# A two-layer streaming encoder step: VectorE work of the delta-rule stage placed elsewhere in its queue

## The edit

The operands of the next group are made in three parts, behind the chain steps of the slots that hold the updates of levels 1, 2 and 3. The scaling of the sample states by their decay goes from the update of level 1 of the sample tile to behind the loop. The inversion of the prompt's spreads goes ahead of the sample's centring, and the prompt's normalisation ahead of the sample's inversion; TensorE's transposes of the prompt's reciprocals move accordingly, and the output chunks around them are divided anew. The tables of step numbers follow the new order.

```diff
+                def operands(p, parts=(0, 1, 2)):
+                    if 0 in parts:
+                        dve.wait_ge(sem("exps_ready"), l * len(PAIRS) + p + 1)
...
+                    if 0 in parts:
+                        V.tensor_tensor(BK[:, 0, :, 0:w], EN, BA[:, :, ts], ALU.mult)
+                        V.tensor_tensor(BK[:, 1, :, 0:w], EN, K_[:, :, ts], ALU.mult)
+                    if 1 in parts:
+                        V.tensor_tensor(ARS[p][:, :, 0, :], EPP, KK[:, :, ts], ALU.mult)
+                        V.tensor_tensor(ARS[p][:, :, 1, :], EP, R_[:, :, ts], ALU.mult)
+                    if 2 not in parts:
+                        return
                     if p < 2:
...
-                    if v == 1 and p + 1 < len(PAIRS):
-                        operands(p + 1)
-                    if p == 2 and v == 1:
-                        dve.wait_ge(sem("state_rhs_in"), nth(l, "state_rhs_in"))
-                        V.tensor_tensor(STC, STC, PCX[:].rearrange("p g b -> p b g").unsqueeze(3).broadcast_to([P, NSTR, GC, HD]), ALU.mult)
...
                     for t, c, part in steps:
                         chain(t, c, part)
+                    v, update = divmod(k - len(PAIRS[p]), 2)
+                    if p + 1 < len(PAIRS) and update and 1 <= v <= 3:
+                        operands(p + 1, (v - 1,))
 
                 dve.wait_ge(sem("rhs_in"), (l + 1) * (CHUNKS + 1))
                 V.tensor_tensor(RH[:], PS[:, 0, 0:G], mv_rows(PT), ALU.add).then_inc(sem("rhs_ready"), 1)
+                dve.wait_ge(sem("state_rhs_in"), nth(l, "state_rhs_in"))
+                V.tensor_tensor(STC, STC, PCX[:].rearrange("p g b -> p b g").unsqueeze(3).broadcast_to([P, NSTR, GC, HD]), ALU.mult)
...
                 V.tensor_tensor(CSP[:, :, PARTS[0]], CSP[:, :, PARTS[0]], GA[:, :, PARTS[0]], ALU.mult)
+                dve.wait_ge(sem("var_root"), nth(l, "var_root"))
+                invert(slice(0, PT * NH)).then_inc(sem("inverse_rows"), 1)
                 dve.wait_ge(sem("sample_mean_in"), nth(l, "sample_mean_in"))
...
                 fence().then_inc(sem("sample_states"), 1)
-                dve.wait_ge(sem("var_root"), nth(l, "var_root"))
-                invert(slice(0, PT * NH)).then_inc(sem("inverse_rows"), 1)
+                dve.wait_ge(sem("inverse_spread"), nth(l, "inverse_spread"))
+                normed(PARTS[0], SPREADS[0]).then_inc(sem("yr_ready"), 1)
                 dve.wait_ge(sem("sample_var_root"), nth(l, "sample_var_root"))
                 invert(slice(PT * NH, TT * NH)).then_inc(sem("sample_inverse_rows"), 1)
-                dve.wait_ge(sem("inverse_spread"), nth(l, "inverse_spread"))
-                normed(PARTS[0], SPREADS[0]).then_inc(sem("yr_ready"), 1)
...
                 end.then_inc(sem("sample_delta"), 1)
-                out_chunks(0, others[3:])
+                pe.wait_ge(sem("inverse_rows"), nth(l, "inverse_rows"))
+                for g in range(GC):
+                    for i in range(PT):
+                        end = turn(PS[:, 4 + g, i * P:(i + 1) * P], INV_ROWS[:, i * G + g * P:i * G + (g + 1) * P])
+                end.then_inc(sem("inverse_spread"), 1)
+                out_chunks(0, others[3:4])
...
                 end.then_inc(sem("sample_var_in"), 1)
+                out_chunks(0, others[4:])
                 pe.wait_ge(sem("sample_states"), nth(l, "sample_states"))
                 block_ready(b0 + 1)
-                out_chunks(1, others[:3])
-                pe.wait_ge(sem("inverse_rows"), nth(l, "inverse_rows"))
-                for g in range(GC):
-                    for i in range(PT):
-                        end = turn(PS[:, 4 + g, i * P:(i + 1) * P], INV_ROWS[:, i * G + g * P:i * G + (g + 1) * P])
-                end.then_inc(sem("inverse_spread"), 1)
+                out_chunks(1, others[:2])
                 pe.wait_ge(sem("sample_inverse_rows"), nth(l, "sample_inverse_rows"))
...
-                out_chunks(1, others[3:])
+                out_chunks(1, others[2:])
```

More of the change, by code:

```diff
@@ L150 @@
         "state_turned", "decay_in", "a_in", "gate_in", "kk_summed", "bonus_summed", "tails_turned", "v_turned", "pool_out", "k_turned",
-        "values_turned", "stateT_in", "state_rhs_in", "mean_in", "var_in", "sample_mean_in", "sample_var_in",
-        "inverse_spread", "sample_inverse_spread", "sample_state_in", "prompt_state_in"),
+        "values_turned", "stateT_in", "state_rhs_in", "mean_in", "var_in", "sample_mean_in", "inverse_spread",
+        "sample_var_in", "sample_inverse_spread", "sample_state_in", "prompt_state_in"),
     "scalar_steps": (
@@ L159 @@
         "tails_ready", "pool_in", "tails_out", "v_out", "masks_cast", "attn_split",
-        "centred", "sample_centred", "sample_states", "inverse_rows", "sample_inverse_rows", "yr_ready", "sample_yr_ready", "mixed"),
+        "centred", "inverse_rows", "sample_centred", "sample_states", "yr_ready", "sample_inverse_rows", "sample_yr_ready", "mixed"),
 }
@@ L1329, in _ @@
                 fence().then_inc(sem("masks_cast"), 1)
-                def operands(p):
-                    dve.wait_ge(sem("exps_ready"), l * len(PAIRS) + p + 1)
+                def operands(p, parts=(0, 1, 2)):
+                    if 0 in parts:
+                        dve.wait_ge(sem("exps_ready"), l * len(PAIRS) + p + 1)
                     w = len(PAIRS[p]) * P
```

## The computation

```python
def step(S, inp):
    r_t, w_t, k_t, v_t, kk_t, a_t = inp
    s_kk = jnp.einsum('bhvk,bhk->bhv', S, kk_t)
    S = (S * w_t[:, :, None, :] - s_kk[..., None] * (kk_t * a_t)[:, :, None, :]
         + v_t[..., None] * k_t[:, :, None, :])
    return S, jnp.einsum('bhvk,bhk->bhv', S, r_t)
...
mean = jnp.mean(y, axis=-1, keepdims=True)
var = jnp.mean(jnp.square(y - mean), axis=-1, keepdims=True)
y = ((y - mean) * lax.rsqrt(var + GN_EPS)).reshape(B, T, GROUP_W) * ln_w + ln_b
y = (y + bonus.reshape(B, T, GROUP_W)) * g
```

## The kernel as it stood

| | value |
|---|---|
| time, median of three | 2722.5 us |
| profiled execution, its own time | 2732.62 us |
| span of that execution | 2730.8 us |
| PE busy | 2649.0 us, 97% of the span |
| DVE busy | 986.2 us, 36% |
| ACT busy | 755.2 us, 28% |
| first layer's stretch from 718 to 840 us | PE 102.24 us busy of 122, granted clock 0.92 |
| second layer's stretch from 2060 to 2184 us | PE 104.21 us busy of 124, granted clock 0.92 |

### Profiler output for the unedited kernel

The page is one execution under the profiler, slowest core; times in us unless marked ns, Lnnn a source line. Parts: engine busy times, 40 slices in busy tenths (PEclk is TensorE's granted clock), DMA queues, the critical chain, the costliest instruction groups (busy, mean ns, idle before and its releaser), DMA issues.

```text
span 2730.8 us, 48570 instructions
## 1 busy us (share of the span) xinstructions
PE 2649.0 (97%) x21066; PEld 2587.9 (95%) x21066; DVE 986.2 (36%) x1489; ACT 755.2 (28%) x1078; POOL 892.0 (33%) x440
## 2 busy tenths in 40 slices
PE   8999999999889999999999999999998899999998
PEld 8999999998779999999999999999987899999998
DVE  6222201775654622210262221028656553222102
ACT  4222211422422422221242222124133142222211
POOL 5333333432111533333253333325312043333331
PEclk9999999999889999999999999999999999999999
DMA  4222222323002222222222222222230022222221
GB/s 119 70 76 77 68 77 64 91 61 108 16 3 70 63 69 77 73 71 76 71 73 69 77 75 70 75 72 77 68 94 16 10 63 85 69 77 72 75 71 68
DMA packets 356052, 188.38 MB, mean 69 GB/s; under 512 B 16330, under 2 KB 354086, under 8 KB 355912
## 3 DMA queue, kind: packets, MB, share of 16 engines
q1 hardware_dynamic: 355668, 186.25, 23.6%
q10 hardware_dynamic: 244, 0.08, 0.0%
HBM read 179.50 MB, written 6.80 MB: 68 GB/s over the span
## 4 chain that ended last, share of the span: by engine, by line
PE 89%; DVE 5%; DVEq 2%; ACT 1%; issue 1%; DMA 1%; ACTq 0%; SPq 0%; POOL 0%
PE ps L1521 26%; PE ps L1523 26%; PE ps L1522 25%; PE ps L1567 3%; PE ps L1510 1%; PE ps L2020 1%; DVE xT L1016 1%; PE ps L2036 1%; PE ps L2032 1%; DVE ps L1012 1%; DVE h_split L1036 1%; PE ps L1717 1%; DMA w_raw<-in_ffn_w_gate 1%; PE ps L1540 0%; ACT h_split L636 0%
## 5 line engine op out<-in xcount | busy, mean ns | idle before, releaser
L561 POOL TENSOR_TENSOR w_lo<-w_raw,w_hi 128x1024 fp32r<-128x1024 f32 (+1 forms) x330 | 783.6, 2376 | 1671.0 <-ACT w_hi L621 1669.9
L1521 PE MATMUL ps<-h_split,w_hi 128*128 128x384 f32 (+1 forms) x3520 | 1103.2, 313 | 10.8 <-DVEq L1496 5.0
L1523 PE MATMUL ps<-h_split,w_lo 128*128 128x384 f32 (+1 forms) x3520 | 1092.9, 310 | 0.0
L1522 PE MATMUL ps<-h_split,w_hi 128*128 128x384 f32 (+1 forms) x3520 | 1082.5, 308 | 0.0
L1521 PEld LDWEIGHTS ps<-h_split,w_hi 128*128 128x128 f32 x3520 | 661.0, 188 | 17.8 <-DVEq L1496 5.4
L1523 PEld LDWEIGHTS ps<-h_split,w_lo 128*128 128x128 f32 x3520 | 667.3, 190 | 0.0
L1522 PEld LDWEIGHTS ps<-h_split,w_hi 128*128 128x128 f32 x3520 | 662.6, 188 | 0.4
L621 ACT ACTIVATE w_hi<-w_raw 128x1024 fp32r<-128x1024 f32 (+1 forms) x330 | 342.8, 1040 | 821.1 <-DMA w_raw<-in_ffn_w_down 375.9
L1521 PE MATMUL ps<-hidden_split,w_hi 128*128 128x384 f32 (+1 forms) x1344 | 419.7, 312 | 0.0
L1523 PE MATMUL ps<-hidden_split,w_lo 128*128 128x384 f32 (+1 forms) x1344 | 416.6, 310 | 0.0
L1098 DVE TENSOR_TENSOR scratch<-ps,square_sums 128x640 f32<-128x640 f32 x176 | 144.4, 824 | 752.1 <-PE ps L1523 749.5
(11 more groups left out here) (320 smaller groups left out, 2003.8 us busy)
## 6 DMA issues: line engine op xcount, KB each, us to landing
w_raw<-in_ffn_w_gate SPq DMA_DIRECT2D x88, 512.0 KB, 3.8
w_raw<-in_ffn_w_up SPq DMA_DIRECT2D x88, 512.0 KB, 3.8
w_raw<-in_ffn_w_down SPq DMA_DIRECT2D x64, 448.0 KB, 3.6
w_raw<-in_w_in SPq DMA_DIRECT2D x42, 512.0 KB, 4.1
w_raw<-in_ffn_w_down SPq DMA_DIRECT2D x32, 512.0 KB, 3.8
w_raw<-in_w_out SPq DMA_DIRECT2D x16, 512.0 KB, 3.8
token_rows<-in_x_prompt SPq DMA_DIRECT2D x4, 512.0 KB, 5.5
k_cache<-in_cache_sb_k SPq DMA_DIRECT2D x2, 1024.0 KB, 5.7
```

Of the source, the lines that this page charges most:

```text
L561: nc.gpsimd.tensor_tensor(WLO[s][:, 0:n], RAW[s][:, 0:n], WHI[s][:, 0:n].bitcast(F32), ALU.subtract).then_inc(sem(f"lo_ready{s}"), 1)
L1521: MM(out, hi, mov[:, 0, cols], start=first, stop=False)
L1522: MM(out, hi, mov[:, 1, cols], start=False, stop=False)
L1523: return MM(out, lo, mov[:, 0, cols], start=False, stop=last)
```

## Timing with the edit

The kernel now needs 0.77% less time.

The kernel takes 2705.24 us after the change (median, 2704.17 to 2707.43) against 2723.45 us before: ratio 0.9923, 95% interval 0.9903 to 0.9942. A second comparison, with more executions, is among the experiments: 0.9931, 0.9917 to 0.9944, which is 18.8 us. The profiled execution's own time went from 2732.62 to 2707.43 us, its span from 2730.8 to 2705.5 us.

A forecast was written before the change was run, and what follows sets the result against it. In each layer's rule stage, TensorE and VectorE alternate and whichever holds the next small step back sets the end. 8.0 us of waits plus about 2 of clock make 10 us a layer, 20 for two: 2703 us, range 2694 to 2712.

The forecast's parts named there:

- four places per layer: Rule stage of each layer: four TensorE waits behind VectorE work that the change moves; 1.7, 3.1, 1.1 and 2.5 us.
- The operands ahead of level 1's update and ahead of the state: Next pair's operands in one piece: 1.7 us ahead of the inverse's update, 3.1 of 3.5 us for the state (L1439).
- The state scaling: About 1.1 us of the longest right-hand-side wait, 1.9 us; the 1.2 us scaling fits the 1.56 us hole behind the loop.
- The closing order: End of the rule stage, L1521: the late normalisation costs TensorE a wait of 2.5 us, forecast to be saved.
- The prompt's normalisation: Closing part: head reciprocals start when VectorE idles anyway, so the normalisation begins some 4 us earlier.
- The sample's last part: Last part of the sample's operands, about 2.2 us, meets a VectorE hole of 1.84 us and gives back some 0.4.
- the 2 us a layer that the clock was to give back: Matmuls taking 54 instead of 29 ns after the 3.1 us gap, for some 5 us; about 2 us back without it.
- 8.0 us of waits a layer: Sum of the forecast wait savings per layer: 1.7 + 3.1 + 1.1 + 2.5 - 0.4 us.
- The strongest way to end slower: Parts land ahead of chain steps, saving nothing; new half-rate stretch, 3 us a layer: 2728.5 us; slower by over 0.2%: 0.02.

## Looking back

### Why the prediction was right, and which step of it missed

The forecast was 2703 us, 20 us less than before, and 2705.24 us were measured, 18.2 us less. The main cause is the one that it named: TensorE waited in four places per layer for VectorE work that wasn't needed there, and the change moved this work into VectorE's idle time. The four stages lose 1.9, 3.2, 1.1 and 2.8 us at a like clock, 9.0 us a layer and 18 us for two. The changed kernel compared once more, over more executions, took 18.8 us less (ratio 0.9931, 0.9917 to 0.9944).

- The operands ahead of level 1's update and ahead of the state, forecast at 1.7 and 3.1 us from the waits: the first pair's stage went from 26.54 to 24.64 us and the second's from 34.00 to 30.8 us. With this part alone, the kernel took 12.0 us less (interval 7.9 to 15.8), the first two stages were those of the changed kernel, and the last two were those of before. The right mechanism and nearly the right size.
- The state scaling, forecast at 1.1 us: 1.14 us (24.28 to 23.14 us), when it moved alone, by the same stage of the kernel with only the closing order changed, both at clock 1.00.
- The closing order, forecast at 2.5 us: the stage went from 26.49 to 23.69 us at clock 1.00. The wait of 2.5 us is gone, and 0.3 us more. The prompt's normalisation starts 12.4 us into the stage instead of 17.4 (808.15 - 795.77 against 827.08 - 809.66), 5 us earlier where 4 were forecast.
- The sample's last part was to overrun a hole of 1.84 us and give back 0.4 us. It gave nothing back: its strided copy took 0.18 us instead of 1.24 us. In its old place it lay beside a GpSimd operation (766.30 to 767.74 us) and ended as that one did, at 767.78 us; in its new place GpSimd idles. The forecast took the old duration for the work's own.
- The step that missed is the 2 us a layer that the clock was to give back. The trace before shows matmuls at 54 ns behind the 3.1 us gap, 1.2 GHz (granted clock 0.50 from 769.3 to 772.5 us), where the same ones took 29 ns ahead of it, 2.4 GHz (1.00 from 763 to 766 us), and the forecast let this stretch vanish with the gap. The stretch behind the gap did vanish, but another, worth 1.5 us, stands at the start of the stage instead, at a granted clock of 0.50 from 749.0 to 752.3 us: the clock of the stage is 0.94 after and 0.95 before, and the stage lost the wait and next to nothing more. The new stretch goes with the split of the operands: six of six profiled layers with the operands in three parts have it, and one of ten with the operands in one piece. Why the clock falls there stays open. That the idle gap itself had cost clock is shown by filling it, in the kernel before, with matmuls that nobody reads: the clock of the stage rose from 0.95 to 1.00 in both layers, about 1.6 us. The filler held TensorE back by 1.4 us in turn, and that kernel became no faster (ratio 1.0017, 1.0003 to 1.0031).

So 8.0 us of waits a layer were in truth 9.0, and 2 us of clock about nothing by these stages. The first miss makes up for half of the second, and that the total came within 2.2 us is in part luck.

How much of a stage runs slow varies even within one execution: in the kernel before, the sample tile's stage took 25.77 us at 0.93 in one layer and 29.46 us at 0.77 in the other. The Trainium skill, "TensorE: Matmul & The Clock Gate", section "What's actually happening", calls it run-variable how many matmuls run slow at a kernel's start. These traces show such a spread inside a kernel, the 0.93 and 0.77 just given; no run here looks at the start.

What stays open is whether a typical execution gains some clock as well. With the closing order of before, four of eight profiled layers lost 1.3 to 1.5 us to a lower clock in the last stage, and with the new order none of eight. The sample tile's stage ran at 0.77 to 1.00 in ten layers with the operands in one piece and at 0.93 in all six with them split. The interval of the second comparison, 15.3 to 22.6 us, holds 18 us with and without such a share.

The strongest way to end slower, moved parts that land ahead of chain steps again, is real where the operands stay in one piece: put as one piece behind the chain step of level 1, they bring a wait of 1.9 us for the next right-hand side, and the first pair's stage is back at 26.54 us. Split in three, no such wait appears.

### What to carry to other kernels

Price a reordering from the waits of the engine that sets the end, one stage at a time: here they gave 8.0 of 9.0 us a layer, part by part. Before a moved piece is laid against the idle hole that is to take it, ask what its old duration held besides its own work. A stretch at a lower clock behind a gap is not a sure gain when the gap goes, as the new order can have such a stretch elsewhere: compare the same stage over layers and executions, at a like granted clock, and count the wait alone.

### What the runs showed of the hardware

In these traces VectorE and GpSimd hold each other up, and who overlaps whom changes with the order of work. VectorE's timeline of the kernel before, first pair:

```profile
735.48 1.76 DVE L1338 TENSOR_TENSOR alpha_rho<-exps,kk 128x512 f32<-128x512 f32 x1
737.17 0.68 DVE L1339 TENSOR_TENSOR alpha_rho<-exps,xs 128x512 f32<-128x512 f32 x1
```

GpSimd's timeline of the kernel before, beside it:

```profile
734.92 1.78 POOL L601 TENSOR_TENSOR sb_qkv<-sb_qkv,rule_masks 128x512 f32<-128x512 f32 x1 [1.76 <-PE ps L2020]
```

VectorE's timeline of the kernel after, the same two products:

```profile
733.40 0.68 DVE L1341 TENSOR_TENSOR alpha_rho<-exps,kk 128x512 f32<-128x512 f32 x1
734.00 0.68 DVE L1342 TENSOR_TENSOR alpha_rho<-exps,xs 128x512 f32<-128x512 f32 x1
```

The first of these products of two SBUF tensors took 1.76 us before, beside a GpSimd operation that ended at 736.70 us, and 0.68 us after, away from it; that GpSimd operation took 1.78 us where others of its kind took 1.27 us. The Trainium skill, "SBUF — State Buffer", section "Who interferes with whom", has it that a VectorE instruction with two SBUF inputs contends with a GpSimd instruction that reads SBUF, and that issue order decides which of them blocks: by that the trace agrees, with 1.76 against 0.68 us, and the product that was held began at 735.48 us, behind the GpSimd operation's 734.92 us. The copy in the second pair of the kernel before, on the timelines of VectorE and GpSimd:

```profile
766.54 1.24 DVE L1343 COPY stream_decay<-exps 128x16 f32<-128x16 f32 x1
766.30 1.44 POOL L601 TENSOR_TENSOR sb_qkv<-sb_qkv,rule_masks 128x512 f32<-128x512 f32 x1 [2.93 <-PE ps L2020]
```

The old operands in one piece, from 734.28 to 737.93 us in the first pair, held about 1.1 us of such waiting in the first pair and those of the second 1.06 us in this copy (1.24 us, and 0.18 us in its new place); no run here moves a piece off the GpSimd operation without splitting it. A split can move it to another operation, as with the 1.49 us of one part after the change, beside 0.43 us for its twin.
